# Expert-row sums of the context tokens: one half on VectorE, the other on TensorE

### Which function is being tuned?

```python
def layer(x, mod, P, rope, k_ext, v_ext):
    sh_m, sc_m, g_m, sh_f, sc_f, g_f = jnp.split(mod, N_MOD, axis=-1)
    h = rmsnorm(x, P['norm_mix_g']) * (1.0 + sc_m) + sh_m
    proj = h @ P['w_in']
    ...
    x = x + g_m * mixed
    h = rmsnorm(x, P['norm_ffn_g']) * (1.0 + sc_f) + sh_f
    x = x + g_f * peer(h, P['peer_wq'], P['peer_keys'], P['peer_u'], P['peer_v'])
    return x, k, v

def peer(h, wq, keys, u_tab, v_tab):
    ...                                   # idx, gate: top 16 experts of each of 8 heads
    def block(args):
        xt, it, gt = args
        ue = jnp.take(u_tab, it, axis=0)
        ve = jnp.take(v_tab, it, axis=0)
        a = jax.nn.gelu(jnp.einsum('td,ted->te', xt, ue))
        return jnp.einsum('te,ted->td', gt * a, ve)
    ...
```

### Which lines change?

In groups 0 and 2 VectorE adds only columns 0 to 511 of each row. ScalarE writes the diagonal, and TensorE accumulates columns 512 to 1023 in PSUM bank 1, as for latents; ScalarE copies that bank to SBUF at the end of the group. An "up" place is free when both have read it (a second counter, left_free, for VectorE's half). Since bank 1 is taken while the latent mixer runs, the latent attention output has one bank (0) instead of two. The turns of all three engines are new: the added jobs of TensorE and ScalarE stand between mixer jobs, and on VectorE the first modulation job of layer 1, which stood 62 jobs ahead of the first latent dot of group 1 (picks not counted), stands 54 behind it. The list of PSUM banks (BANKS) is new too.

```diff
+SPLIT = (0,2)
...
 TURNS_PE = (
-    251, 337, 50, 61, 1, 3, 1, 2, 12, 11, 4, 3, 1, 2, 1, 4, 3, 7, 3, 3, 1, 3, 2, 5, 2, 3, 1, 2, 2, 6, 4, 2, 1, 3, 3, 5, 3, 4, 2, 2, 2, 5,
...
+    162, 44, 1, 8, 1, 5, 1, 11, 1, 2, 1, 2, 1, 9, 1, 3, 1, 5, 2, 3, 1, 8, 1, 3, 2, 5, 1, 3, 2, 4, 3, 2, 2, 2, 3, 11, 1, 2, 1, 6, 2, 2, 1,
...
+ON_PE = [grp for grp, (_, st) in enumerate(GROUPS) if st == L_ or grp in SPLIT]
...
-        def out_bank(st, c):
-
-            return psum[:, c % 2, :] if st == L_ else psum[:, 7, c * CTX:(c + 1) * CTX]
+        def out_bank(l, st, c):
+
+            if st == C_:
+                return psum[:, 7, c * CTX:(c + 1) * CTX]
+            return psum[:, 0 if 2 * l in SPLIT else c % 2, :]
...
-                pool.wait_ge(s[("u_free", "v_free")[table]], (u + UNIT0[grp]) * TOPK + k + 1)
+                i = (u + UNIT0[grp]) * TOPK + k
+                pool.wait_ge(s[("u_free", "v_free")[table]], i + 1)
+                if table and i >= ROWS and ALL_UNITS[(i - ROWS) // TOPK][0] in SPLIT:
+                    pool.wait_ge(s["left_free"], left_rows(i - ROWS) + 1)
...
-                if t == 0 and c >= 2:
-                    pe.wait_ge(s["attn_ready"], attended(l, st, c - 2))
+                places = 1 if 2 * l in SPLIT else 2
+                if t == 0 and c >= places:
+                    pe.wait_ge(s["attn_ready"], attended(l, st, c - places))
...
-                    for b in range(2):
+                    for b in (1,) if grp in SPLIT else (0, 1):
                         m = pe.matmul(acc[:, b, :], diag[:, k % 4, :], row(1, k)[:, b * 512:(b + 1) * 512],
                                       start=(u % PEER_HEADS == 0 and k == 0), stop=last)
                     m.then_inc(s["v_free"], 1)
...
-                act.copy(out_tok[L_], acc).then_inc(s["acc_read"], 1)
+                if grp in SPLIT:
+                    act.copy(out_tok[C_][:, 4:8, :], grid(acc[:, 1, :], 4)).then_inc(s["acc_read"], 1)
+                else:
+                    act.copy(out_tok[L_], acc).then_inc(s["acc_read"], 1)
...
-                    if GROUPS[a][1] == L_:
+                    if a in ON_PE:
                         add(a, UNIT0[a] + b, n)
...
-            def add(g, u, p):
-
+            def add(grp, u, p):
+
+                g = u + UNIT0[grp]
+                chunks, free, before = (8, "v_free", g * TOPK + ROWS) if grp not in SPLIT else (4, "left_free", left_rows(g * TOPK))
                 for k in range(PER_PIECE * p, PER_PIECE * (p + 1)):
                     dve.wait_ge(row_landed[1][k % ROWS], row_value(g, k))
-                    x = grid(row(1, k), KC)
+                    x, out = grid(row(1, k)[:, 0:chunks * P], chunks), out_tok[C_][:, 0:chunks, :]
+                    dve.wait_ge(s[free], before + k)
                     if u == 0 and k == 0:
-                        dve.wait_ge(s["v_free"], g * TOPK + ROWS)
-                        m = dve.tensor_scalar(out_tok[C_], x, wts[:, k:k + 1], None, ALU.mult)
+                        m = dve.tensor_scalar(out, x, wts[:, k:k + 1], None, ALU.mult)
                     else:
-
-                        dve.wait_ge(s["v_free"], g * TOPK + k + ROWS)
-                        m = dve.scalar_tensor_tensor(out=out_tok[C_], in0=x, scalar=wts[:, k:k + 1], in1=out_tok[C_],
-                                                     op0=ALU.mult, op1=ALU.add)
-                    m.then_inc(s["v_free"], 1)
+                        m = dve.scalar_tensor_tensor(out=out, in0=x, scalar=wts[:, k:k + 1], in1=out, op0=ALU.mult, op1=ALU.add)
+                    m.then_inc(s[free], 1)
```

More of the change, by code:

```diff
@@ L186 @@
 AHEAD_FROM = 18
+SPLIT = (0,2)
 UP_BEHIND = TOPK
-WEIGH_EARLY = (L_,C_)
+WEIGH_EARLY = (L_, C_)
 def pick_jobs(grp, u, parts=range(PICK_PARTS)):
@@ L325 @@
 TURNS_PE = (
[3 rows of a table removed]
-TURNS_ACT = (
[4 rows of a table removed]
-TURNS_DVE = (
[9 rows of a table removed]
[10 rows of a table added]
+TURNS_ACT = (
[7 rows of a table added]
+TURNS_DVE = (
[9 rows of a table added]
 BANKS = (
     "45672456745637456745674567456742567456745674567456745674567456745674567456745674532674532674532674532674532674"
-    "53267453267453267453267453236745674567456745674567456746574657465746574657465746574657465746574657465746574657"
-    "46574657465746574657465746574623572346574657465723465723465723465723465723465723465723465723465723465723465746"
-    "574657465746574657456745647523642375236475")
+    "53267453267453267453267453267453267453623745674567456745647564756475647564756475647564756475647564756475647564"
+    "75647564756475647564756475647523642375647564756423756423756423756423756423756423756423756423756423756423756475"
+    "647564756475647564765476547623542376235476")
 def in_turns(turns):
@@ L547, in mixer_peer_kernel @@
         idx_ready best_ready gexp_ready
-        u_free gelu_ready w_ready diag_ready v_free acc_read ht_mm back_mm back_read
+        left_free u_free gelu_ready w_ready diag_ready v_free acc_read ht_mm back_mm back_read
         dve_link act_link pads_ready wlink topk_link y_mm y_copied""".split()
@@ L594, in tile_of, with unit_on_pe, tile_on_pe, left_rows @@
             return GROUP_TILE0[grp] + u // PEER_HEADS
[L596 to L601, removed]
+        def unit_on_pe(grp, g):
+            return g - sum(UNITS[i] for i in range(grp) if i not in ON_PE)
+        def tile_on_pe(grp, tile):
+            return tile - sum(UNITS[i] // PEER_HEADS for i in range(grp) if i not in ON_PE)
+        def left_rows(i):
+            g = i // TOPK
+            return i - TOPK * sum(UNITS[j] for j in range(ALL_UNITS[g][0]) if j not in SPLIT)
         def idx_of(grp, u):
@@ L916, in pair_values @@
                         _, rows, _ = unit_of(st, n)
-                        ins = pe.matmul(out_bank(st, c)[rows, t * P:(t + 1) * P], v_tok[:, b, rows], probsT[st][:, n % 2, i * P:(i + 1) * P],
+                        ins = pe.matmul(out_bank(l, st, c)[rows, t * P:(t + 1) * P], v_tok[:, b, rows], probsT[st][:, n % 2, i * P:(i + 1) * P],
                                         start=(i == 0), stop=(i == len(blocks) - 1))
@@ L933, in att_values @@
                 for i, b in enumerate(blocks):
-                    m = pe.matmul(out_bank(st, c)[rows, t * P:(t + 1) * P], v_tok[:, b, rows], probsT[st][:, n % 2, i * P:(i + 1) * P],
+                    m = pe.matmul(out_bank(l, st, c)[rows, t * P:(t + 1) * P], v_tok[:, b, rows], probsT[st][:, n % 2, i * P:(i + 1) * P],
                                   start=(i == 0), stop=(i == len(blocks) - 1))
@@ L994, in add @@
                 if p == 0 and u % PEER_HEADS == 0:
-                    pe.wait_ge(s["acc_read"], latent_tile(grp, tile_of(grp, u)))
+                    pe.wait_ge(s["acc_read"], tile_on_pe(grp, tile_of(grp, u)))
                 if p == 0 and u == 0:
@@ L999, in add @@
                     pe.wait_ge(row_landed[1][k % ROWS], row_value(g, k))
-                    pe.wait_ge(s["diag_ready"], latent_unit(grp, g) * TOPK + k + 1)
+                    pe.wait_ge(s["diag_ready"], unit_on_pe(grp, g) * TOPK + k + 1)
                     last = u % PEER_HEADS == PEER_HEADS - 1 and k == TOPK - 1
-                    for b in range(2):
+                    for b in (1,) if grp in SPLIT else (0, 1):
                         m = pe.matmul(acc[:, b, :], diag[:, k % 4, :], row(1, k)[:, b * 512:(b + 1) * 512],
@@ L1009, in back @@
                 tile = GROUP_TILE0[grp] + t
-                if GROUPS[grp][1] == L_:
-                    pe.wait_ge(s["acc_read"], latent_tile(grp, tile) + 1)
-                else:
+                if grp in ON_PE:
+                    pe.wait_ge(s["acc_read"], tile_on_pe(grp, tile) + 1)
+                if grp in SPLIT:
+                    pe.wait_ge(s["left_free"], left_rows((UNIT0[grp] + UNITS[grp]) * TOPK - 1) + 1)
+                elif GROUPS[grp][1] == C_:
                     pe.wait_ge(s["v_free"], (tile + 1) * PEER_HEADS * TOPK + ROWS)
@@ L1515, in pair_out @@
                     dve.wait_ge(s["pair_out"], done("pav", l, st, m))
-                    dve.tensor_copy(mix[:, c, COLS[st]], out_bank(st, c)[:, 0:WIDTH[st]]).then_inc(s["attn_ready"], 1)
+                    dve.tensor_copy(mix[:, c, COLS[st]], out_bank(l, st, c)[:, 0:WIDTH[st]]).then_inc(s["attn_ready"], 1)
             def top8(vals, idxs, src, step):
@@ L1662, in _ @@
                     if GROUPS[a][1] == C_:
-                        add(UNIT0[a] + b, b, n)
+                        add(a, b, n)
                 elif kind == "weigh":
```

### What did one profiled run look like?

The page is one execution under the profiler, slowest core; times in us unless marked ns, Lnnn a source line. Parts: engine busy times, 40 slices in busy tenths (PEclk is TensorE's granted clock), DMA queues, the critical chain, the costliest instruction groups (busy, mean ns, idle before and its releaser), DMA issues.

```text
span 4074.2 us, 34281 instructions
## 1 busy us (share of the span) xinstructions
PE 3116.3 (76%) x9936; PEld 1435.7 (35%) x9936; DVE 2893.8 (71%) x6522; ACT 1061.7 (26%) x2249; POOL 2559.9 (63%) x2564
## 2 busy tenths in 40 slices
PE   6898785089877777778777897867777777777777
PEld 4655652045522222223222446432222222222223
DVE  2278896956576667898865898887676766667672
ACT  4333521034222222222221325112222222222222
POOL 0044565645577777766777755757777777777774
PEclk8899996599999999999999999989999999999999
DMA  7677699899999999999999987979999999999998
GB/s 271 237 274 258 209 339 377 315 406 378 399 408 392 404 407 398 409 356 383 398 407 401 377 337 263 368 275 408 409 404 392 408 402 390 409 407 389 409 409 304
DMA packets 394008, 1485.66 MB, mean 365 GB/s; under 512 B 44124, under 2 KB 46878, under 8 KB 377952
## 3 DMA queue, kind: packets, MB, share of 16 engines
q0 software_dynamic: 368640, 1342.34, 85.1%
q1 hardware_dynamic: 25184, 141.13, 8.9%
HBM read 1480.42 MB, written 2.88 MB: 364 GB/s over the span
## 4 chain that ended last, share of the span: by engine, by line
DMA 30%; PE 26%; POOL 20%; issue 12%; DVE 9%; ACT 3%; SPq 0%; DVEq 0%; ACTq 0%; POOLq 0%
POOL rows_ring L685 20%; DMA rows_ring<-in_peer_v,idx 18%; PE psum L774 9%; PE psum L1003 8%; DMA rows_ring<-in_peer_u,idx 8%; DVE rows_ring L1589 3%; PE psum L904 2%; DVE mix L1604 2%; DMA ring<-in_ada 1%; PE psum L761 1%; DMA rows_ring<-in_peer_v,idx_c 1%; PE psum L895 1%; PE psum L917 1%; ACT area L1225 1%; PE psum L730 1%
## 5 line engine op out<-in xcount | busy, mean ns | idle before, releaser
L1003 PE MATMUL psum<-rows_ring,diag 128*128 128x512 f32 x4096 | 2033.8, 622 | 740.6 <-DMA rows_ring<-in_peer_v,idx 529.1
L1589 DVE SCALAR_TENSOR_TENSOR rows_ring<-rows_ring,psum 128x1024 f32<-128x1024 f32 x1024 | 1248.2, 1220 | 673.8 <-DMA rows_ring<-in_peer_u,idx 652.0
L1003 PEld LDWEIGHTS psum<-rows_ring,diag 128*128 128x128 f32 x4096 | 708.1, 191 | 2017.3 <-DMA rows_ring<-in_peer_v,idx 1303.0
L685 POOL DMA_INDIRECT rows_ring<-in_peer_v,idx x1024 | 969.3, 947 | 482.5 <-PE psum L1003 276.9
L685 POOL DMA_INDIRECT rows_ring<-in_peer_u,idx x1024 | 991.6, 968 | 395.2 <-issue 282.7
L1253 ACT ACTIVATE diag<-ident,wts 128x128 f32<-128x128 f32 x1024 | 389.4, 398 | 1587.6 <-PE psum L1003 1586.9
L685 POOL DMA_INDIRECT rows_ring<-in_peer_u,idx_c x256 | 312.5, 1221 | 463.6 <-DVE idx_c L1576 216.2
L774 PE MATMUL psum<-area,ring 128*128 128x128 f32 (+2 forms) x1600 | 389.0, 404 | 6.9 <-ACT area L1099 6.0
L685 POOL DMA_INDIRECT rows_ring<-in_peer_v,idx_c x256 | 286.3, 1118 | 149.1 <-DVE mix L1604 82.1
L1589 DVE SCALAR_TENSOR_TENSOR rows_ring<-rows_ring,area 128x1024 f32<-128x1024 f32 x256 | 312.6, 1223 | 40.8 <-DMA rows_ring<-in_peer_u,idx_c 39.2
L1604 DVE SCALAR_TENSOR_TENSOR mix<-rows_ring,wts,mix 128x1024 f32<-128x1024 f32 x254 | 326.4, 1285 | 14.2 <-DMA rows_ring<-in_peer_v,idx_c 13.2
(11 more groups left out here) (205 smaller groups left out, 2410.4 us busy)
## 6 DMA issues: line engine op xcount, KB each, us to landing
ring<-in_ada SPq DMA_DIRECT2D x48, 1024.0 KB, 9.2
ring<-in_win SPq DMA_DIRECT2D x32, 1024.0 KB, 8.0
ring<-in_wout SPq DMA_DIRECT2D x16, 1024.0 KB, 7.5
ring<-in_wq SPq DMA_DIRECT2D x16, 1024.0 KB, 8.1
rows_ring<-in_peer_u,idx POOLq DMA_INDIRECT x1024, 7.7
rows_ring<-in_peer_v,idx POOLq DMA_INDIRECT x1024, 7.7
ring<-in_dft SPq DMA_DIRECT2D x12, 1024.0 KB, 7.8
rows_ring<-in_peer_u,idx_c POOLq DMA_INDIRECT x256, 6.5
```

Source lines behind the costliest of these rows:

```text
L685: pool.indirect_dma_start(row(table, k), None, (peer_u, peer_v)[table], bass.IndirectOffsetOnAxis(ap=idx_of(grp, u)[:, k:k + 1], axis=0)). ...
L1003: m = pe.matmul(acc[:, b, :], diag[:, k % 4, :], row(1, k)[:, b * 512:(b + 1) * 512], start=(u % PEER_HEADS == 0 and k == 0), stop=last)
L1589: dve.scalar_tensor_tensor(out=row(0, k), in0=row(0, k), scalar=1.0, in1=h, op0=ALU.mult, op1=ALU.mult, accum_out=dots[(u + UNIT0[grp]) % ...
```

### How fast was the old version?

| | before |
|---|---|
| time of the profiled execution | 4075.99 us |
| span of its trace | 4074.2 us |
| TensorE matmul busy | 3116.3 us (76%) |
| VectorE busy | 2893.8 us (71%) |
| ScalarE busy | 1061.7 us (26%) |
| GpSimd busy | 2559.9 us (63%) |
| moved by DMA | 1485.66 MB, mean 365 GB/s |
| chain that ended last | DMA 30%, PE 26%, POOL 20%, issue 12%, DVE 9%, ACT 3% |

### What did the forecast say?

Gathers bound most of the span (DMA share 1.01, 820 to 2230 us); beside the latent mixer VectorE and TensorE set the pace together. 4071 - 35 (layer 0, net) + 10 (layer 1) = 4046 us, range 3985 to 4105 us.

### What happened to the run time?

New time over old: 1.0071, so slower.

The changed kernel takes 4099.97 us, the median of four runs (4093.74 to 4109.73), against 4071.03 us before (also four runs): 1.0071 times the time before, 95% interval 1.0053 to 1.0089. It is slower by 0.7%. The profiled execution took 4093.74 us; its span is 4091.9 us, 17.7 us longer than that of before. The medians differ by 29 us: the profiled execution was the fastest of the changed kernel, and that of before (4075.99 us) stood above its median.

The account below looks back on a forecast made before the run.

Parts of the forecast that it names:

- The cost of an add: Context adds in groups 0 and 2: halving saves VectorE about 0.64 us a row and costs TensorE about 1.0 us.
- Layer 0: Context experts beside the latent mixer: TensorE's idle tail takes the adds, so the stage ends 60 us earlier.
- The modulation put off: Five modulation blocks (10 MB) moved behind layer 0's first latent dot pass while gathers fill the DMA: 25 us.
- the net gain: Layer 0's earlier stage end less the cost of the modulation blocks moved behind it: 35 us gained.
- Layer 1: the step that failed: Context stage of layer 1: TensorE needs 421 + 127 = 548 us where the stage lasts 530; 10 us lost.
- The rival in the prediction: TensorE's in-order queue stalls behind waiting mixer jobs: layer 1 +50 us, layer 0 gains 20, 4101 us; chance of slower 0.30.

### Why was the prediction wrong?

The prediction was 4046 us, faster; measured were 4100 us, slower by 29. Its range, 3985 to 4105 us, holds the time, its direction is wrong.

**Main cause.** The change pays in layer 0 and loses more in layer 1. With the split in layer 0 alone, and layer 1 as it was, the kernel took 4037 us, 34 us less than the 4071 us before; the split in layer 1, with its turns and its single attention bank, then adds 63 us. In layer 1 the context experts run beside the latent mixer, until the first latent expert rows are there. The first dot product with a latent row came 528 us after the first with a context row, instead of 461, and all of this loss lies ahead of the mixer's output projection: that part grew from 340 to 422 us, and 250 of the stretch's 254 gathers now stand in it instead of 189, at a DMA share of 0.93. The projections behind it, from which the indices of the latent rows come, still took 107 us (120 before), now with the DMA at 0.16 instead of 0.85. TensorE, onto which the adds were moved, was busy for 386 of the 461 us and became busy for 476 of 528. The 56 us that VectorE was spared shortened nothing.

**The cost of an add.** An add takes one expert row into the sum. Predicted: VectorE saves 0.64 us a row, TensorE pays 1.0 us. Measured: 1285 to 749 ns, a saving of 0.54 us, and 1.02 us (260.8 us over 256 rows). Half the columns did not halve the instruction: over these two lengths it costs 1.05 ns a column and 0.21 us besides. The Trainium skill, "VectorE: DVE Perf Modes", section "The TRN2 errata", gives (N+151)/0.96 ns for an f32 tensor_tensor of N columns; by it, an estimate, 512 columns fewer save 0.533 us. The trace agrees on the saving (0.536 us); its fixed part, for this other instruction, is larger than the page's 0.157 us.

**Layer 0.** Predicted: the stage of context experts ends 60 us earlier. Measured: the first latent dot came 76 us earlier (763.0 to 687.1 us). The mechanism was right: there had been a tail, 640 to 820 us, in which TensorE was busy for 33 of 180 us, and the adds went there and beside the mixer. VectorE also lost a wait: before, between 640 and 763 us, it stood 24.8 us for modulation products, which the change puts behind this stage. How much of the 76 us comes from that and how much from the split was not run.

**The modulation put off.** Predicted: five modulation jobs that move behind the first latent dot bring 10 MB at the saturated rate, 25 us. Measured: the following stretch grew by 35 us. Five modulation products had been counted, but the fetches run four blocks ahead of them: 14 blocks of 1 MB changed sides (10 before, 24 after, behind the first latent dot). The term was right and too small by 10 us. It nearly cancels the 16 us by which the gain was too small, so that the net gain, 41 us by the traces and 34 by the median times, came near the 35 predicted partly by luck.

**Layer 1: the step that failed.** The prediction added up TensorE's work, 421 + 127 = 548 us, set it against a stage of 530 us, and booked 10 of the 18 us of excess as loss. That prices the busy time of one engine over the whole stage, with no gaps, and puts at nothing what the new turns do to the gathers. Measured was a loss of 63 us by the run without layer 1's part (58 by the traces: 67 in the stretch, 9 less behind it). The end of this stage is set by the first latent indices, and ahead of the projections that lead to them stand nearly all gathers and 112 of the 128 adds. TensorE got 90 us more to do in the stretch and gave up only 23 of its 75 idle us, and the gathers, almost done at 2583 us, then stood still for 113 us.

The rival in the prediction, that TensorE's in-order queue stalls behind mixer jobs that wait for VectorE or ScalarE, put layer 1 at +50 us, the gain of layer 0 at 20, and the whole at 4101 us. That it met the time is luck: layer 0 gained 41 by the traces and layer 1 lost 58, and the stalls are not what was seen. In the stretch TensorE's idle time fell from 75 to 52 us, and the gathers waited 56 us for places to be freed instead of 80.

**What sets the length of that stretch.** Two readings are left, and the runs don't decide between them. By the one it is the amount of TensorE's work, by the other the order, in which rows stand ahead of the projections and none beside them. With half of the columns left out of each TensorE add in layer 1, TensorE had 36 us less to do, but the kernel gained only 11 us, and the gathers still stood for 115 us. With the last 24 rows moved behind the attention, beside the projections, the time stayed, 4099 against 4100 us, but the stand was only moved: 99 us of it were left, 67 of them now at the end of the attention. With both edits the kernel took 4074 us, 24 us less than with the move alone; ahead of the stand 210 gathers took 346 us instead of 345 at a DMA share of 0.95, though TensorE had 30 us less to do, and it waited 29 us for rows instead of 8. So 36 of the 90 us that TensorE had been given are worth 11 to 24 of the 63 us. With the cheaper adds the first part goes at the pace of the gathers, and the length then depends on how many of them stand there; that this is where most of the loss lies is read from the traces and not shown by a run.

**What stays open.** Whether turns that spread the rows evenly could bring the stretch near TensorE's own 476 us, which would still be 15 more than before. The one attempt, with all engines tied to VectorE's former places, took 4231 us for a new reason: VectorE's part of the rows held up the gathers for 230 us of a stretch of 620. That the single attention bank costs nothing is read from the trace alone: in that stretch TensorE's only wait for the attention output to be copied out is 0.8 us, ahead of the output projection. It wasn't run by itself.

### What carries over to other kernels?

Before work is moved to another engine, add it to what that engine does ahead of the event that ends the stage, not to its busy time over the whole stage, and count the transfers that stand ahead of that event too: here 90 us more work on TensorE and 61 more gathers ahead of the output projection made the stretch 67 us longer. The same move gained where the receiving engine had an idle tail (33 of 180 us busy, layer 0) and lost where it was nearly full (386 of 461 us, layer 1), so such a change is best tried for each place alone. If a cheaper version of the moved work gives back little, look for what the engine then waits for. A transfer that is put off into a stretch where the DMA is full comes back at about its full price, and the blocks that are fetched ahead of their use count too.

### What was not expected of the hardware?

From 820 to 2230 us, where the DMA share is 1.01, the DMA moved 397 GB/s before the change and after it, and 15.2 MB more in such a stretch showed up as 35 us. In layer 1, 210 gathers at a share of 0.95 and 355 GB/s took the same time (345 and 346 us) with TensorE busy for 315 or for 285 us of it: below a share of 1, too, the engine's saving was not used.
